# Eight normed blocks turned by transposing DMAs in place of TensorE and ScalarE

**Profile.** One profiled execution on the slowest core, in us unless ns is written; L12 is line 12 of the kernel. 1 busy time (PEld: TensorE's weight loads), 2 busy tenths in 40 slices (PEclk: granted clock), 3 DMA queues, 4 the chain that ended last, 5 costly groups with the idle time before them and its releaser, 6 DMA issues.

```text
span 1338.2 us, 18796 instructions; the slowest of 8 cores (1331.3 to 1338.2 us)
## 1 busy us (share of the span) xinstructions
PE 1303.0 (97%) x6452; PEld 601.1 (45%) x6452; DVE 582.7 (44%) x806; ACT 503.1 (38%) x779; POOL 230.7 (17%) x509
## 2 busy tenths in 40 slices
PE   6899999999999999999999999999999999999997
PEld 2344444444444444444444444444444444444443
DVE  4888535666653355223462445323363322221122
ACT  5888446887542242221252242221143111111111
POOL 3323222000221130011131121011021102000000
PEclk9999999999999999999999999999999999999999
DMA  8899799535776459527487639826286629963032
GB/s 187 162 189 207 159 207 162 94 65 86 190 192 142 138 111 170 103 48 128 87 227 150 151 98 164 147 34 110 62 212 166 156 96 168 172 111 52 16 112 95
DMA packets 53231, 178.13 MB, mean 133 GB/s; under 512 B 6161, under 2 KB 6289, under 8 KB 52882
## 3 DMA queue, kind: packets, MB, share of 16 engines
q0 software_dynamic: 30672, 97.14, 46.4%
q1 hardware_dynamic: 22320, 79.73, 17.2%
q10 hardware_dynamic: 146, 0.05, 0.0%
HBM read 240.47 MB, written 33.55 MB: 205 GB/s over the span
## 4 chain that ended last, share of the span: by engine, by line
PE 87%; DMA 4%; DVE 4%; issue 2%; POOL 1%; ACT 1%; DVEq 0%; ACTq 0%; POOLq 0%; SPq 0%
PE psum L919 42%; PE psum L990 23%; PE psum L928 11%; PE psum L978 7%; DMA wring<-w_outs 2%; PE psum L958 2%; PE psum L1000 2%; DMA WORK<-hbuf 1%; DMA WORK<-x 1%; DVE WORKB L1214 1%; DVE psum L1182 1%; DVE WORK L1203 1%; POOL wring L1383 1%; DVE A L1286 0%; DMA VEC<-vecs 0%
## 5 line engine op out<-in xcount | busy, mean ns | idle before, releaser
L919 PE MATMUL psum<-XN,wring 128*128 128x512 bf16 x2816 | 632.2, 379 | 7.0 <-DVE A L1220 3.4
L919 PEld LDWEIGHTS psum<-XN,wring 128*128 128x128 bf16 x2816 | 273.3, 98 | 332.6 <-issue 10.2
L990 PE MATMUL psum<-wring,A 128*128 128x512 bf16 x1408 | 307.3, 379 | 0.0
L1220 DVE TENSOR_TENSOR A<-A,psum 128x512 bf16<-128x512 bf16 x176 | 120.2, 685 | 300.6 <-PE psum L919 299.6
L1048 ACT ACTIVATE A<-psum 128x512 bf16<-128x512 f32 x176 | 104.8, 597 | 370.2 <-PE psum L919 370.1
L928 PE MATMUL psum<-XN,wring 128*128 128x512 bf16 x896 | 209.8, 383 | 5.9 <-DMA wring<-e_in 4.2
L990 PEld LDWEIGHTS psum<-wring,A 128*128 128x128 bf16 x1408 | 137.1, 98 | 162.1
L1182 DVE TENSOR_TENSOR psum<-psum,GAIN 128x1024 f32<-128x1024 f32 x63 | 77.6, 1232 | 255.9 <-ACT WORKB L1022 255.9
L1022 ACT ACTIVATE WORKB<-psum 128x1024 bf16<-128x1024 f32 x63 | 64.5, 1023 | 325.0 <-PE psum L990 245.4
L1359 POOL TENSOR_SCALAR STAT<-STAT 128x1 f32<-128x1 f32 x143 | 31.8, 222 | 680.5 <-ACT WORKB L1022 509.7
L928 PEld LDWEIGHTS psum<-XN,wring 128*128 128x128 bf16 x896 | 86.1, 98 | 112.2 <-issue 13.7
(11 more groups left out here) (124 smaller groups left out, 611.3 us busy)
## 6 DMA issues: line engine op xcount, KB each, us to landing
wring<-w_gu POOLq DMA_DIRECT2D x88, 512.0 KB, 18.1
hbuf<-WORK SPq DMA_DIRECT2D x48, 512.0 KB, 5.7
WORK<-hbuf SPq DMA_DIRECT2D x48, 512.0 KB, 5.9
wring<-w_dn POOLq DMA_DIRECT2D x44, 512.0 KB, 7.7
WORK<-x SPq DMA_DIRECT2D x32, 512.0 KB, 8.8
wring<-e_in POOLq DMA_DIRECT2D x40, 256.0 KB, 12.4
wring<-w_outs POOLq DMA_DIRECT2D x20, 512.0 KB, 5.6
out<-WORK SPq DMA_DIRECT2D x15, 512.0 KB, 2.9
```

The costliest lines, as they stand in the source:

```text
L919: ins = e.matmul(ps(s.bank), lhsT=W[:, c, s.up * P:(s.up + 1) * P], rhs=XN[s.half][:, c, toks(s.tile)], start=(c == 0), stop=(c == KC - 1))
L990: ins = e.matmul(ps(it.pair + q), lhsT=A[:, it.b // 4, c, blk(it.b % 4)], rhs=W[:, c % 2, q * NT:(q + 1) * NT], start=(c == 0), stop=(c == ...
L1220: e.tensor_tensor(out=a, in0=a, in1=ps(s.bank), op=ALU.mult).then_inc(sems["up"], 1)
```

**Old kernel.**

- time, median of 3 runs (lowest, highest): 1341.22 us (1340.22, 1343.55)
- the profiled execution's own time: 1339.76 us
- its span, slowest core: 1338.2 us
- spans of the 8 cores: 1331.3 to 1338.2 us
- granted TensorE clock, mean of each core: 0.998 to 0.999
- TensorE busy: 1303.0 us, 97%
- VectorE busy: 582.7 us, 44%
- ScalarE busy: 503.1 us, 38%
- GpSimd busy: 230.7 us, 17%
- chain that ended last, on TensorE: 87%

**Task.**

```python
def rms_norm(x, g):
    xf = x.astype(jnp.float32)
    y = xf * lax.rsqrt(jnp.mean(xf * xf, axis=-1, keepdims=True) + RMS_EPS)
    return y.astype(x.dtype) * g

def swiglu(h, w_gate, w_up, w_down):
    return (jax.nn.silu(h @ w_gate) * (h @ w_up)) @ w_down

def even_mixer(h, w_in, ...):          # layer 0: RG-LRU and a gated short convolution
    z = h @ w_in
    ...
    return jnp.concatenate([ya, yb], axis=-1) @ w_out

for layer in range(2):
    hn = rms_norm(h, norm_mix_pre[layer])
    m = even_mixer(hn, ...) if layer % 2 == 0 else odd_mixer(hn, ...)
    h = h + rms_norm(m, norm_mix_post[layer])
    f = swiglu(rms_norm(h, norm_ffn_pre[layer]), w_gate[layer], w_up[layer], w_down[layer])
    h = h + rms_norm(f, norm_ffn_post[layer])
```

**Patch.** The items of kind "n" of half 1 skip `turned` and `evicted`. Right behind the step that writes the normed block (`pre2`), SyncE waits for it and issues one transposing DMA of the whole block, `xt` to `XN[1]`, with a semaphore for each block. The readers of `XN` wait on whichever semaphores stand for the blocks they read. A buffer `xt` comes free when its DMA has landed. In SyncE's order the DMA of block i-1 stands before the load of block i+3.

```diff
@@ -437,6 +439,7 @@
                 self.post3(it)
             if i >= 1:
                 self.pre2(its[i - 1])
+                self.turned_by_dma(its[i - 1])
             if i + ahead < len(its):
                 self.hload(its[i + ahead])
             if i >= lag:
@@ -445,6 +448,7 @@
             yield 1
         self.pre1(its[-1])
         self.pre2(its[-1])
+        self.turned_by_dma(its[-1])
         yield 1
         for it in its[len(its) - lag:]:
             self.turned(it)
@@ -454,7 +458,7 @@
     @staticmethod
     def item(what, l, half, b):
         last = what == "d" and l == 1
-        return Step(halves=False, what=what, l=l, half=half, b=b, normed=not last,
+        return Step(halves=False, by_dma=(what, half) == ("n", 1), what=what, l=l, half=half, b=b, normed=not last,
                     src="x" if what == "n" or (what == "o" and l == 0) else "h",
                     dst=None if what == "n" else ("out" if last else "h"),
                     post=POST_MIX if what == "o" else POST_FFN, pre=PRE_FFN if what == "o" else PRE_MIX)
@@ -565,17 +569,35 @@
         self.give_up_b((("pe", it.pt),), 2 * j, 2 * j + 1)
 
     def evicted(self, it):
-        if not it.normed:
+        if not it.normed or it.by_dma:
             return
         self.add("evict", it=it)
-        self.xnv[(it.half, it.b)] = it.ev
+        self.xnv[(it.half, it.b)] = ("xe", it.ev)
+
+    def turned_by_dma(self, it):
+        if not it.by_dma:
+            return
+        self.turns[it.b] += 1
+        done = (f"tn{it.b}", 16 * self.turns[it.b])
+        self.add("dma_turn", it=it, read=("pe", self.xn_read.get((it.half, it.b // 4), 0)), done=done)
+        j = it.xt
+        self.give_up_b((done,), 2 * j, 2 * j + 1)
+        self.xnv[(it.half, it.b)] = done
+
+    def normed_blocks(self, half, blocks):
+        waits = {}
+        for b in blocks:
+            name, count = self.xnv[(half, b)]
+            waits[name] = max(waits.get(name, 0), count)
+        return tuple(waits.items())
 
     def gated(self, u, hc, tile, up):
         v = self.sig("up" if up else "silu")
         k, free = self.bank("f", (("up" if up else "silu", v),))
         pv = self.sig("pe")
         half = self.ffn_half
-        xv = max(self.xnv[(half, b)] for b in range(4 * tile, 4 * tile + 4))
+        xv = self.normed_blocks(half, range(4 * tile, 4 * tile + 4))
+        self.xn_read[(half, tile)] = pv
         self.add("gated", unit=u, hc=hc, tile=tile, up=up, half=half, bank=k, free=free, pv=pv, xv=xv, v=v,
                  sv=self.n["silu"])
         self.use(u)
@@ -764,7 +787,8 @@
             s["bv"], s["bvf"] = self.bank("m", (("vn", s.vn),))
             s["pv"] = self.sig("pe")
             s["VN"], s["VNf"] = self.tmpb(("pe", self.n["pe"]))
-            self.add("sp_v", s=s, unit=uv, xv=self.xnv[(half, b)])
+            self.xn_read[(half, b // 4)] = self.n["pe"]
+            self.add("sp_v", s=s, unit=uv, xv=self.normed_blocks(half, (b,)))
             self.use(uv)
             vs.append(s)
             s["ssq"], s["rstd"] = self.sig("ssq"), self.sig("rstd")
@@ -853,6 +877,8 @@
             sems[name] = st.enter_context(nc.semaphore("s_" + name))
         for k in range(NWS):
             sems[f"w{k}"] = st.enter_context(nc.semaphore(f"weights{k}"))
+        for k in range(NB):
+            sems[f"tn{k}"] = st.enter_context(nc.semaphore(f"turned{k}"))
         for k in range(NHST):
             sems[f"ld{k}"] = st.enter_context(nc.semaphore(f"hload{k}"))
             sems[f"st{k}"] = st.enter_context(nc.semaphore(f"hstore{k}"))
@@ -1414,6 +1440,11 @@
                     sp.wait_through(s.before)
                     src = x if it.src == "x" else hbuf
                     e.dma_start(out=hst(it.slot), in_=rows(src, it)).then_inc(sems[it.loaded[0]], 16)
+                elif s.kind == "dma_turn":
+                    it = s.it
+                    sp.wait_ge("xn", it.xv)
+                    sp.wait_ge(s.read[0], s.read[1])
+                    e.dma_start_transpose(out=XN[it.half][:, :, blk(it.b)], in_=xt(it.xt)).then_inc(sems[s.done[0]], 16)
                 elif s.kind == "hstore":
                     it = s.it
                     sp.wait_ge("hres", it.hv)
@@ in tensor_program: gated (inproj and sp_v likewise) @@
-                    pe.wait_ge("xe", s.xv)
+                    pe.wait_through(s.xv)
```

More of the change, by code:

```diff
@@ L127, in __init__ @@
         self.xnv = {}
+        self.xn_read = {}
+        self.turns = [0] * NB
         self.yv = {}
```

**Estimate beforehand.** The prediction took TensorE to bound the kernel where the change acts. Turns of 3.6 us plus waits of 1.8 us, less 1.2 us given back, made 4.2 us of gain: 1337.0 us, range 1334.3 to 1346.0.

**Outcome.** Run time went up by 1.2%.

The changed kernel takes 1357.82 us (median) against 1340.72 us for the kernel before on the same chip: a ratio of 1.0125, 95% interval 1.0107 to 1.0142, so 17.1 us slower by the medians and 16.8 us by the ratio.

The account below looks back on a forecast made before the run.

Parts of the forecast that it names:

- What leaves TensorE: Half 1's normed blocks: eight turns of 0.45 us, 3.6 us, and 1.8 us of waits leave TensorE's path; upper sum 5.4 us.
- The price of a transfer: Eight added 256 KB transfers on the DMA engines: at 171 GB/s each takes 1.5 us, 12 us in all.
- The load of x 3 to 4 us later: SyncE's loads of x behind the transfers: ScalarE reaches silu about 206.5 instead of 203.31, giving back 1 to 2 us.
- The hand-over of the last block: Before the mixer's second tile: the last turned block has over 10 us to spare, so no wait is expected.
- The way to the other side: Turns over 10 us keep bf16 buffers, squares of blocks 4 to 7 hold ScalarE, TensorE stands 10 us: 1346 us; slower 0.28.

**Why the prediction was wrong.**

The forecast was 1337.0 us, 4.2 us of gain, with a range up to 1346.0 us; the kernel became 17.1 us slower, 1357.82 us. The main cause: each transposing DMA (a turn, for short) moves its block of 256 KB as some 1024 packets of 256 bytes, which share the sixteen DMA engines with the weight loads. Undisturbed it lands in 3.1 us; beside them the last of the eight took 21.8 to 25.3 us on the eight cores. On the slowest core TensorE stood 12.9 us once, because the earlier turns had held up ScalarE and its silu, and 9.5 us once, for the last turned block. With the weight loads of this stretch cut to an eighth and the turns left as they are, the loss was gone (ratio 0.9998).

**What leaves TensorE.** The forecast took 8 x 0.45 = 3.6 us of transpositions and 1.8 us of waits off the path. This was right in kind. The 1.8 us were the slowest core's; on the eight cores these waits were 0.5 to 1.8 us, and a further 0.3 us, which another wait for VectorE took, stayed. On the core whose timelines were compared it was 3.6 + 0.9 = 4.5 us, and it came off the path in full: 12.9 and 9.5 us of waits and 3.6 us of slower matmuls, less 4.5 us, are the 21.5 us that this core lost.

**The price of a transfer: the step that failed.** It was taken by bytes, 262144 B at 171 GB/s = 1.5 us each; even undisturbed a turn took 3.1 us to land. SyncE's queue, which carries the turns, moved 3559 packets, nearly all short, in 7.5 us when almost alone, and 255 in 9 us beside the weights. A plain copy of the same bytes in the same 256-byte pieces, with nothing transposed, took as long to land (24.4 us for the last) and kept 12.2 of the 16.8 us (ratios 1.0091 and 1.0125); in 2048-byte pieces, 128 packets a block, the last landed in 10.6 us and the kernel took 1343.72 us, 3.4 us more than the kernel before. So it is the number of packets foremost; the bytes come in the second place at most.

The Trainium skill (DMA: Bandwidth & Descriptors, "Queues, rings and completion order") says that each DMA engine goes round between the queues that it has work for, one packet at a time, a packet there being several descriptors, typically some 9 to 17. By that rule a transfer cut into many short pieces needs more turns at the engine, each behind work of the other queue; the comparison of 256-byte and 2048-byte pieces agrees in direction. In the profile's packets it does not come out one for one: 255 passed while the weights had 553. And copies of 8 packets an engine still took up to 10.7 us against 2.3 us undisturbed.

**The load of x 3 to 4 us later, so 1 to 2 us given back.** The chain was the right one (load, squares, silu, banks), its size was not; this was the second step to fail. Only the first four turns stand ahead of a load of x, not each of the eight. On the slowest core SyncE was held 11.3 us in issuing the third turn, the load of block 5 took 16 us, and that block's bf16 buffer came free only when a turn that took 15.5 us had landed. ScalarE stood 13 us, and TensorE 12.9 us on this core and 4.3 to 12.9 us over all. With the loads put ahead of the turns the kernel still took 1355.23 us, as ScalarE then waited for the buffers.

**The hand-over of the last block was held to be safe, with over 10 us to spare: this failed too.** From its issue to its use were 15.6 us, and the turn took 24.7. The spare time was measured from the norm and never set against a landing time in the burst of weight loads that begins there, though loads issued into the same burst were slow in the kernel before, one of 32 KB too (DMA issues from 180 to 215 us, median us to landing last):

```profile
GAIN<-gains SPq DMA_DIRECT2D x2, 512.0 KB, 11.8
...
INVC<-invc SPq DMA_DIRECT2D x1, 32.0 KB, 19.6
```

This wait was put at nothing in the sum. With the last block alone turned by DMA it was there again, 3.5 to 7.3 us on the eight cores, and the kernel took 1346.90 us, about 8 us more than before.

**The clock behind a wait.** The forecast had no term for it. The granted clock fell from 2.4 to 1.2 GHz in both long waits of the slowest core, and five groups of eight matmuls behind them took 12.24 in place of 8.65 us: 3.6 us.

**The way to the other side that was named** was a turn of over 10 us that keeps its buffer and so holds ScalarE. That happened. It was priced at 1346 us, near what the kernel took with the last block turned on TensorE and the other seven by DMA (1347 and 1349 us); the wait for the last block, which came on top, was not in it.

**What to carry to other kernels.**

Price a new DMA by its packets and by who else is on the engines when it runs: take landing times of other transfers in that very stretch, and hold the slowest of them against the time until its first reader. Here moving half a microsecond of TensorE a block to the DMA engines cost waits of 4 to 13 us beside the weight loads, and merely broke even (ratio 0.9998) with these cut to an eighth. And count a long wait of TensorE as longer than it is: behind those of 12.9 and 9.5 us the matmuls started at the lower clock.

**What the runs showed of the hardware.**

- A transposing DMA of 128 x 1024 in bf16, SBUF to SBUF, lands in 3.1 us undisturbed; a plain copy in 256-byte pieces takes 2.9 to 3.5 us, one in 2048-byte pieces 2.3 us. The Trainium skill (Advanced Engine Details and Errata, "X-Bar Transpose (TRN2)") says "TRN2 transpose DMAs are as fast as regular DMAs"; this case agrees for the landing, undisturbed, beside a plain copy in the same pieces (3.1 against 2.9 to 3.5 us).
- Issuing one took SyncE 1.2 us undisturbed, against 0.6 us for the plain copy, and up to 11.3 us while earlier turns were still in flight (up to 11.6 us with seven turns). SyncE then issues the loads behind it late. It is not the transposition alone: behind plain copies in 256-byte pieces SyncE took 3.2 to 6.0 us to issue a load of 512 KB, against 0.3 to 0.6 us in the kernel before. Which limit holds it was not tried.
- Packets of 256 bytes got through seldom beside the weight loads: 255 in 9 us, or 16 on each engine, while the other queue moved 553. The exact rule by which the engines choose is left open.
- TensorE's granted clock fell from 2.4 to 1.2 GHz within waits of 12.9 and 9.5 us. The eight matmuls that take 1.73 us at 2.4 GHz took up to 3.4 us behind a wait (with the last block alone turned by DMA, behind one of 7.3 us).
